# One weight chunk, two loads: splitting each 1 MB transfer by columns in an eight-core decoder layer

**Profiler page.** The page is one execution under the profiler, slowest core; times in us unless marked ns, Lnnn a source line. Parts: engine busy times, 40 slices in busy tenths (PEclk is TensorE's granted clock), DMA queues, the critical chain, the costliest instruction groups (busy, mean ns, idle before and its releaser), DMA issues.

```text
span 825.2 us, 6308 instructions; the slowest of 8 cores (813.1 to 825.2 us)
## 1 busy us (share of the span) xinstructions
PE 648.8 (79%) x2668; PEld 216.8 (26%) x2668; DVE 91.3 (11%) x202; ACT 64.8 (8%) x145; POOL 21.5 (3%) x63
## 2 busy tenths in 40 slices
PE   4699999999999999677768677676666666666674
PEld 0353333322333443122123132121122122112221
DVE  0110040010404120120130000000000000000004
ACT  0000100200013132120100000000000000000000
POOL 5000000000011000000000000000000000000000
PEclk9888888888999999997989999999999999999998
DMA  9999998896999999999999999999999999999992
GB/s 274 343 321 170 320 286 251 273 316 239 328 344 334 332 340 332 348 338 318 340 344 347 337 334 346 344 342 328 345 348 344 327 348 345 347 324 346 347 344 92
DMA packets 35844, 262.58 MB, mean 318 GB/s; under 512 B 4304, under 2 KB 4336, under 8 KB 5504
## 3 DMA queue, kind: packets, MB, share of 16 engines
q1 hardware_dynamic: 34472, 247.87, 89.1%
q0 software_dynamic: 1344, 14.30, 7.2%
HBM read 261.30 MB, written 7.73 MB: 326 GB/s over the span
## 4 chain that ended last, share of the span: by engine, by line
DMA 63%; PE 35%; DVE 1%; SPq 0%; issue 0%; ACT 0%
DMA s_raw<-in_w_dram 63%; PE psum L785 17%; PE psum L789 14%; PE psum L867 1%; PE psum L831 1%; PE psum L908 0%; SPq L253 0%; DVE s_xn L763 0%; PE psum L893 0%; DVE s_r L759 0%; PE psum L984 0%; PE psum L954 0%; DVE s_bst L664 0%; DVE s_r L662 0%; PE psum L855 0%
## 5 line engine op out<-in xcount | busy, mean ns | idle before, releaser
L785 PE MATMUL psum<-s_raw,s_actT 128*40 128x512 f32 (+3 forms) x1152 | 288.5, 633 | 88.4 <-DMA s_raw<-in_w_dram 87.4
L785 PE MATMUL psum<-s_raw,s_uT 128*40 128x512 f32 (+1 forms) x512 | 124.6, 604 | 50.1 <-DMA s_raw<-in_w_dram 50.1
L785 PEld LDWEIGHTS psum<-s_raw,s_actT 128*40 128x40 f32 (+1 forms) x1152 | 80.4, 133 | 267.7 <-issue 163.4
L789 PE MATMUL psum<-s_raw,s_xo 128*112 128x512 f32 (+2 forms) x256 | 117.3, 618 | 0.0
L785 PEld LDWEIGHTS psum<-s_raw,s_uT 128*40 128x40 f32 (+1 forms) x512 | 30.9, 127 | 129.2 <-issue 128.1
L789 PEld LDWEIGHTS psum<-s_raw,s_xo 128*112 128x112 f32 (+1 forms) x256 | 44.7, 181 | 72.0 <-issue 68.9
L705 DVE TENSOR_TENSOR s_scratch<-psum,s_vecs 128x160 f32<-128x160 f32 x16 | 5.2, 324 | 357.3 <-PE psum L1001 357.3
L785 PE MATMUL psum<-s_raw,s_mT 128*40 128x512 f32 x128 | 33.5, 652 | 13.5 <-DMA s_raw<-in_w_dram 13.4
L476 ACT ACTIVATE s_ue<-psum 104x512 f32<-104x512 f32 x16 | 9.6, 597 | 359.4 <-PE psum L785 359.4
L785 PE MATMUL psum<-s_raw,s_oT 128*40 128x512 f32 x96 | 23.0, 598 | 10.3 <-DMA s_raw<-in_w_dram 10.2
L330 ACT ACTIVATE s_tmp_lo<-psum 40x512 f32<-40x512 f32 (+1 forms) x16 | 9.3, 580 | 125.1 <-PE psum L785 65.2
(11 more groups left out here) (177 smaller groups left out, 220.2 us busy)
## 6 DMA issues: line engine op xcount, KB each, us to landing
s_raw<-in_w_dram SPq DMA_DIRECT2D x233, 1024.0 KB, 33.1
s_kvc<-in_kT_b_dram POOLq DMA_DIRECT2D x1, 2304.0 KB, 16.6
s_kvc<-in_v_b_dram POOLq DMA_DIRECT2D x1, 2304.0 KB, 15.1
out_keep_b_dram<-in_cache_b_dram POOLq DMA_DIRECT2D x1, 2016.0 KB, 20.4
s_xo<-in_x_oth_dram SPq DMA_DIRECT2D x2, 896.0 KB, 26.7
s_raw<-in_w_dram SPq DMA_DIRECT2D x2, 512.0 KB, 29.9
out_keep_b_dram<-in_cache_b_dram POOLq DMA_DIRECT2D x1, 480.0 KB, 10.1
s_xs<-in_x_own_dram SPq DMA_DIRECT2D x1, 320.0 KB, 3.2
```

The source lines that it names most:

```text
L785: mm = pe.matmul(out[low:low + x.shape[-1], 0:cols], x, w[:, t], start=first and t < 2, stop=last and t >= tiles - 2)
L789: mm = pe.matmul(other[0:x.shape[-1], 0:cols], x, w[:, t], start=first and t == 0, stop=last and t == tiles - 1)
```

**Old kernel.**

| of the slowest core (core 6) | before |
|---|---|
| time of the profiled execution | 827.01 us |
| its span, first to last instruction | 825.2 us |
| spans of all cores | 813.1 to 825.2 us |
| mean granted TensorE clock, cores 0 to 3 / 4 to 7 | 0.977 / 0.941 |
| TensorE matmuls busy | 648.8 us (79%) |
| DMA queue of SyncE | 247.87 MB, 89.1% of 16 engines' span |
| chain that ended last | DMA 63%, TensorE 35% |
| SyncE waits at line 253 for a free buffer | 492.4 us |
| load of a chunk, issue to landing (median) | 33.1 us |

**Computes.**

```python
qa, ka, va, qb, kb, vb, ga, gb = project_inputs(x, pos, w_in)      # x @ w_in, 2048 wide
o_a = windowed attention with sinks (16 query heads, 2 kv heads)
o_b = combine_dilations(three dilated windows, 8 heads each)
br_a = o_a @ w_branch_a
br_b = o_b @ w_branch_b
mix = (sigmoid(ga) * br_a + sigmoid(gb) * br_b) @ w_out
h = layer_norm(ALPHA * x + mix, ln1_g, ln1_b)
u = square(relu(h @ w_ff1 + b_ff1))                                 # 8192 wide
y = layer_norm(ALPHA * h + u @ w_ff2 + b_ff2, ln2_g, ln2_b)
```

**Change tried.** The load of every chunk but the last becomes two DMAs, one for columns 0 to 1023 of the buffer and one for columns 1024 to 2047. Both add 16 to the semaphore of the buffer, and TensorE waits for 32 times the round instead of 16 times. The last chunk stays as it was.

```diff
                     for half in range(2):
                         sp.dma_start(raw[:, c % RAW, half_of(half)], a["w"][c][:, half_of(half)]).then_inc(half_loaded[half], 16)
                     continue
-                sp.dma_start(raw[:, c % RAW], a["w"][c]).then_inc(loaded[c % RAW], 16)
+                for half in range(2):
+                    sp.dma_start(raw[:, c % RAW, half_of(half)], a["w"][c][:, half_of(half)]).then_inc(loaded[c % RAW], 16)
...
                     if parts == 2:
                         pe.wait_ge(half_loaded[part], 16)
                     else:
-                        pe.wait_ge(loaded[c % RAW], 16 * (c // RAW + 1))
+                        pe.wait_ge(loaded[c % RAW], 32 * (c // RAW + 1))
```

**Forecast.** The prediction took weight arrival by DMA at 341 GB/s to bound about 600 us, from 200 us to the last weight. It added 0 to 3 us for small packets to 831: 832 us, with 825 to 848 us holding 8 times in 10.

**After the run.** Slower: a run takes 1.8% more time than it did.

The changed kernel took 847.33 us (median of four runs, 840.85 to 854.11) against 830.1 us before (median of four, 827.91 to 832.26). In two of its four runs (847.42 and 854.11 us) one half of the chip was in a slower state, so the ratio is taken from the other two (847.24 and 840.85 us): it is 1.0181, with a 95% interval of 1.0118 to 1.0244, slower by about 1.8%.

The account below looks back on a forecast made before the run.

Parts of the forecast that it names:

- likeliest case: Whole kernel: 832 us, from 831 plus 0 to 3 us for extra small packets; within 0.5% had chance 0.56.
- What bounds the kernel: From 200 us to the last weight, weight arrival sets the time, about 600 us at DMA rate; before that TensorE.
- What is added: Per chunk load: 288 packets instead of 144, 18 instead of 9 per engine; bytes, chunk order and TensorE's work unchanged.
- Whether the time of an engine belongs to bytes or to packets: Deciding question in the DMA-bound stretch: whether 384 ns per 8 KB at 341 GB/s goes with bytes or with packets.
- shared limit on bytes: In the late stretches, a limit, the memory most of all, holds 341 GB/s and is left alone by 4 KB pieces.
- The strongest other way: Over 600 us: fixed 19 ns per packet, or equally costly uneven memory load, adds 5%; slower by over 0.5%: 0.32.
- the full case: Over the DMA-bound 600 us, all 19 ns are a fixed price of each packet, adding 5%: 861 us.
- the half case: Over the DMA-bound 600 us, half of the claimed slowdown is true: the kernel ends at 846 us.
- The second form of that way: In weight loads, reading every other 4 KB of a chunk loads memory unevenly, adding 5% to 600 us: 861 us.
- The issuing: On SyncE, two issues a chunk take 0.84 us, under a third of 3.07 us, with 11 to 12 loads queued: hidden.
- A bound on the second DMA: In the chunk loads, the extra small packets add 0 to 3 us to 831 us.

**Why the prediction was right in its range and wrong in its likeliest case.**

The main cause of the slowdown is a fixed price of each DMA packet on engines that have no idle time. A packet here is the piece that one DMA engine moves at once, 8 KB of a partition before the change and 4 KB after it. From about 247 us on the kernel mostly waits for its weights, and between 420 and 700 us the 16 DMA engines are busy to 99.7%. A packet of 8 KB took 309 ns at the median and one of 4 KB 159 ns, so splitting one into two costs 9 ns: 72 ns for the 8 packets of a chunk on each engine, and 9 ns for one more small packet at the end of a second DMA. Measured on one core, the time of a chunk on an engine rose from 3,067 to 3,143 ns, the rate fell from 341 to 333 GB/s, and the time rose from 830.1 to 847.33 us (ratio 1.0181, interval 1.0118 to 1.0244). With packets of 4 KB in a single DMA per chunk the kernel was slower by 1.9%, with 2 KB by 6.3%, and with two DMAs of 8 KB packets, one for the even and one for the odd partitions, not at all (ratio 0.9985, interval 0.9943 to 1.0026). The time lies inside the stated range of 825 to 848 us, but 0.7 us from its upper end; the prediction gave a slowdown of over 0.5% a chance of 0.32.

- **What bounds the kernel.** The prediction said that from 200 us to the last weight the arrival of weights sets the time, and before that TensorE. That held, but for the start: on core 6 TensorE, busy 127 of the 130 us from 200 to 330, held the kernel up until 247 us and not 200. The bytes that the stretches from 200 to 800 us moved less are worth 14.4 us, those of the first 200 us about 1 us, though the rate of the first 60 us fell too, from 322 to 301 GB/s.
- **What is added.** The count, 288 packets a chunk instead of 144, was right.
- **Whether the time of an engine belongs to bytes or to packets.** This is the step that failed. The prediction took an equal 341 GB/s in two stretches, and slices between 314 and 359 GB/s, as signs of a shared limit on bytes that smaller packets leave alone, and made 832 us the likeliest case. A steady rate says nothing on this, since every stretch had the same packets. What would have told is the median of a packet's duration against its mean: 66% of the 8 KB packets on one core took within 3 ns of 309 ns, about the least that such a packet took (307), so an engine mostly ran at its own pace, and its waits (382 ns at the mean, 73 more) came on top. Here these waits did not absorb the fixed price: they came to 586 ns a chunk before the change and 581 after it, so the two added up, and the busy share of 1.00 says that there was no gap left.
- **The strongest other way.** The prediction named a fixed price of each packet, of 19 ns for the full case (861 us) and half of it (846 us), taken from the difference between the best slice and the mean. The mechanism was right; the price was 9 ns, and the time of 847.33 us lies near the half case. The size came out near by luck, for the swing of a slice's rate is not made of this price. The second form of that way, uneven load of the memory from reading every other 4 KB, fell: with each half contiguous the kernel was as slow (ratio 1.0213).
- **The issuing.** The prediction said that two issues of 0.42 us a chunk do not show. The 0.42 us was read from one of the first issues and is not typical: in the kernel before one issue took 2.33 us at the median on core 6, and after the change, for half the bytes, 1.13 us (at most 20.5 us). Added up, the issues that began between 420 and 700 us took 238 us before and 273 us after, and issuing came to 7% of the chain that ended last. But the time does not go there: two DMAs a chunk of 8 KB packets, of even and odd partitions, had 272 us of issues in that stretch and 6% of the chain in SyncE, and were as fast as the kernel before. Why an issue takes longer than the first ones, and why issuing entered the chain, was not settled. The 11 to 12 loads ahead in the queue were a little too many: 33.3 us at 3.07 us a chunk are 10.8.
- **A bound on the second DMA.** It was taken as 0 to 3 us for the small packets. They took 9 ns each, 9 ns on 3,067 a chunk, or 2 us on 600 us, which agrees.

The Trainium skill, page "DMA: Bandwidth & Descriptors", section "Why small descriptors are slow (HBM only)", tells of a fixed overhead of about 3 cycles per packet on a bus of the DMA engine that moves 32 bytes a cycle. With the 850 MHz that the same page gives for the fabric, that is an estimate of 3.5 ns a packet, about two fifths of the price measured here. This case's trace agrees that there is a fixed part, but measures 9 ns, and the measurement decides.

**What to carry to other kernels.**

Where the DMA engines are busy all of a stretch and the chain waits on their loads, as here, the number of packets is part of the time: keep the contiguous run per partition as long as the layout allows, and count a price per packet (9 ns here) even at 4 KB and 8 KB. To tell a limit of the engines from one behind them, look at the durations of single packets: here a median (309 ns) at about the least that the size took (307 ns) told that the engine's own pace counts, which the mean rate of 341 GB/s did not show. The number of DMAs is a separate matter, and here it was free; splitting loads by partition halves was not (1,102.02 us against 824.71).

**What the runs showed of the hardware.**

- A packet took 309, 159 and 84 ns at the median for 8, 4 and 2 KB (307, 156 and 81 ns at the least): 9 ns and 150 ns per 4 KB, which is 27.3 GB/s an engine. The small packet that ends a DMA took 9 ns, except where loads were split by partition halves (11 to 18 ns).
- Splitting each chunk's load into partitions 0 to 63 and 64 to 127 took the kernel to 1,102.02 us, with packets of 378 to 572 ns at the median and rates of 232 to 346 GB/s by core, while even and odd partitions, with the same number and size of packets, took 825.81 us. So it counts which 64 partitions a load takes, and not that there are 64. The two also read different rows of the chunk (64 behind one another, or every other one), and no run here separates what a load writes from what it reads. The Trainium skill, page "SBUF — State Buffer", section "Door 1: The DMA port swizzle (why `[64,N]` ≈ `[32,N]`)", says that partitions 0 to 63 reach only 8 of the 16 ports through which DMA writes, and 64 to 127 the other 8. The two times agree with that, since by the same section alternate partitions reach all 16. That cores 1 and 3 stayed at 232 to 241 GB/s while core 6 reached 346 is not explained by it and stays open.
- A load waited less with smaller loads or smaller packets, so fewer bytes stood ahead of it, and nothing was lost by it: with half chunks in 8 KB packets it took 24.4 us from issue to landing in place of 33.3, and the kernel was as fast; with 4 KB packets it took 22.9 us for whole chunks and 17.5 us for half chunks, and the times were 840.3 and 839.49 us.
